# The even layer behind its projection: prompt scores first, GLA and attention steps alternated on three engines

## The diff under test

TensorE's `token_rows`, `gla`, `gla_rstd` and `attention` become one function that holds the same steps in another order; ScalarE and VectorE get matching orders. Banks and some buffers move, with the waits that go with them. All other functions stay. The core of the diff (the moved steps that are left out are unchanged but for their banks; `gla_heads` is the output copies, the squares and the tanh, `gla_root` the square root, `gla_norm` the mean, its reciprocal and the silu product):

```diff
-        gB = view(RB, l_at, B_PAIRS, T)
-        gdm = view(RB, l_at + 640, B_PAIRS, T)
-        gdl = view(RB, l_at + 1280, B_PAIRS, T)
+        gB = view(RA, 6400, B_PAIRS, T)
+        gdm = view(rs, 0, B_PAIRS, T)
+        gdl = view(rs, 640, B_PAIRS, T)
+        o_squares = view(RB, bd_at, 4 * T)
...
-            step = (64, 128, 256, 256)[b]
-            return PS[:, (0, 512, 1024, 0)[b]:(0, 512, 1024, 0)[b] + 4 * step]\
-                .rearrange("p (a c) -> p a c", a=A_PAIRS)[:, :, 0:CH * (b + 1)]
+            at, step = ((2048, 64), (2560, 128), (3072, 256), (3072, 256))[b]
+            return PS[:, at:at + 4 * step].rearrange("p (a c) -> p a c", a=A_PAIRS)[:, :, 0:CH * (b + 1)]
+
+        turn_banks = [[3], [4], [3, 4], [3, 4]]
+        value_banks = (5, 6, 5, 5, 5)
+        sample_banks = (6, 7, 0, 1)
 
         def pt_slot(b):
...
-                token_rows()
-                gla()
-                attention()
+                gla_and_attention()
...
+            def token_rows(name, banks_, src, done):
+
+                for i, bk in enumerate(banks_):
+                    if bk in (4, 5):
+                        pe.wait_ge(s["l_done"], bk - 3)
+                    rows = P if i < 2 else TS
+                    for p in range(4):
+                        ins = tr(bank(bk)[0:rows, p * P:(p + 1) * P], pr[:, src + p, i * P:i * P + rows], ident[:, :])
+                    ins.then_inc(s[name + "tr"], 1)
+
+            def gla_and_attention():
...
+                def gla_outputs():
+                    pe.wait_ge(s["abd_ready"], 1)
+                    pe.wait_ge(s["sg_ready"], 1)
+                    pe.wait_ge(s["bds_ready"], 3)
+                    for u in range(10):
+                        p, c = divmod(u, NCH)
+                        mm(PS[:, u * P:(u + 1) * P], vp[:, u, :], km_bd[:, p, c, :], start=True, stop=False)
+                        ins = mm(PS[:, u * P:(u + 1) * P], Sg(c if c < 4 else 5)[:, p, :], qe_bd[:, p, c, :],
+                                 start=False, stop=True)
+                    ins.then_inc(s["go_pe"], 1)
+
...
                 def scores(b):
-                    if b == 3:
-                        pe.wait_ge(s["l_done"], 2)
                     if b == 0:
                         pe.wait_ge(s["bias_in"], 32)
+                        pe.wait_ge(s["q_ready"], 8)
+                        pe.wait_ge(s["k_ready"], 4)
+                        pe.wait_ge(s["gate_used"], 1)
+                    if b == 3:
+                        pe.wait_ge(s["abd_ready"], 1)
+                        pe.wait_ge(s["pv_evac"], 2)
...
                 def turn(b):
                     if b == 0:
-                        pe.wait_ge(s["gnormed"], 1)
+                        pe.wait_ge(s["vk_evac"], 2)
                     pe.wait_ge(s["p_ready"], b + 1)
                     if b in (2, 3):
                         pe.wait_ge(s["pt_evac"], b)
...
                 def values(b):
                     pe.wait_ge(s["pt_evac"], b + 1)
+                    if b == 1:
+                        pe.wait_ge(s["abd_ready"], 1)
                     if b in (2, 3):
-                        pe.wait_ge(s["pv_evac"], b - 1)
+                        pe.wait_ge(s["pv_evac"], 2 * b - 3)
...
+                def scores_sample():
+                    pe.wait_ge(s["l_done"], 4)
+                    for p in range(A_PAIRS):
+                        if p == 2:
+                            pe.wait_ge(s["gnormed"], 1)
+                        mm(bank(sample_banks[p]), flip, biasT[:, p, 0:PAST], start=True, stop=False)
+                        mm(bank(sample_banks[p]), qbd[:, 4, p, :], kcT[:, p, :], start=False, stop=True)
+                    for p in range(A_PAIRS):
+                        mm(bank(2)[:, p * 64:(p + 1) * 64], flip, biasT[:, p, PAST:NK_S], start=True, stop=False)
+                        ins = mm(bank(2)[:, p * 64:(p + 1) * 64], qbd[:, 4, p, :], pr[:, T_K + p, TP:T],
+                                 start=False, stop=True)
+                    ins.then_inc(s["qk_pe"], 1)
 
...
                 scores(0)
                 scores(1)
                 scores(2)
-                gla_rstd()
-                scores(3)
+                pe.wait_ge(s["ev_evac"], N_EV)
+                token_rows("v", (0, 1, 2), T_V, s["vtr"])
+                token_rows("k", (3, 4, 5), T_K, s["ktr"])
+                value_turns()
+                key_turns()
+                gla_scores()
+                gla_updates()
                 turn(0)
                 turn(1)
                 values(0)
                 values(1)
                 turn(2)
+                gla_outputs()
+                scores(3)
                 values(2)
+                gla_sums()
                 turn(3)
-                scores_sample(0)
+                gla_spread()
                 values(3)
-                scores_sample(1)
+                scores_sample()
                 turn_sample(0)
...
                 exps(0)
+                rows_out("v", vtok, 0, 0)
+                rows_out("v", vtok, 1, 1)
+                rows_out("v", vtok, 2, 2)
                 exps(1)
+                rows_out("k", ktok, 0, 3)
+                rows_out("k", ktok, 1, 4)
+                rows_out("k", ktok, 2, 5)
+                sc.wait_ge(s["vp_pe"], 1)
+                copy(vp, PS[:, 0:1280].rearrange("p (u e) -> p u e", e=P)).then_inc(s["vk_evac"], 1)
                 exps(2)
-                sc.wait_ge(s["ob_ready"], 4)
+                sc.wait_ge(s["kl_pe"], 1)
+                copy(kl_bd, PS[:, 1536:2816].rearrange("p (a c e) -> p a c e", a=2, e=P)).then_inc(s["vk_evac"], 1)
                 turned(0)
                 turned(1)
                 turned(2)
+                gla_heads()
                 exps(3)
+                gla_root()
                 turned(3)
                 exps_sample(0)
...
                 logits(0)
                 logits(1)
+                ve.wait_ge(s["zero"], 3)
+                bds(kl_bd, T_KB, gdl, 1).then_inc(s["bds_ready"], 1)
                 logits(2)
-                gla_out()
+                bds(km_bd, T_KB, e_mid_n, 2)
+                ve.wait_ge(s["g_exps"], 3)
+                stt(qm, pr[:, T_QB:T_QB + 2, :], B_K ** -0.5, gdm, ALU.mult, ALU.mult).then_inc(s["bds_ready"], 1)
                 probs(0)
+                bds(qe_bd, T_QB, e_b, 4, B_K ** -0.5).then_inc(s["bds_ready"], 1)
                 probs(1)
+                gla_masked()
                 probs(2)
-                logits(3)
+                gla_states()
                 heads_out(0)
                 heads_out(1)
+                logits(3)
+                heads_out(2)
+                gla_norm()
                 probs(3)
-                heads_out(2)
+                gla_out()
                 heads_out(3)
                 logits_sample(0)
```

More of the change, by code:

```diff
@@ new lines, in gla_and_attention, with value_turns, key_turns, gla_scores @@
+            def gla_and_attention():
+                def value_turns():
+                    pe.wait_ge(s["vtok_evac"], 3)
+                    for u in range(10):
+                        p, c = divmod(u, NCH)
+                        ins = tr(PS[:, u * P:(u + 1) * P], vbx[:, p, c, :], ident[:, :])
+                    ins.then_inc(s["vp_pe"], 1)
+                def key_turns():
+                    pe.wait_ge(s["bds_ready"], 1)
+                    pe.wait_ge(s["ktok_evac"], 3)
+                    for u in range(10):
+                        ins = tr(PS[:, 1536 + u * P:1536 + (u + 1) * P], kl_bd[:, u // NCH, u % NCH, :], ident[:, :])
+                    ins.then_inc(s["kl_pe"], 1)
+                def gla_scores():
+                    pe.wait_ge(s["bds_ready"], 2)
+                    pe.wait_ge(s["l_done"], 3)
+                    for u in range(10):
+                        p, c = divmod(u, NCH)
+                        ins = mm(PS[:, 3072 + u * CH:3072 + (u + 1) * CH], km_bd[:, p, c, :], qm[:, p, c * CH:(c + 1) * CH],
+                                 start=True, stop=True)
+                    ins.then_inc(s["ga_pe"], 1)
+                def gla_updates():
+                    pe.wait_ge(s["vk_evac"], 2)
+                    for u in range(10):
+                        ins = mm(PS[:, u * P:(u + 1) * P], kl_bd[:, u // NCH, u % NCH, :], vp[:, u, :], start=True, stop=True)
+                    ins.then_inc(s["su_pe"], 1)
+                def gla_outputs():
+                    pe.wait_ge(s["abd_ready"], 1)
+                    pe.wait_ge(s["sg_ready"], 1)
+                    pe.wait_ge(s["bds_ready"], 3)
+                    for u in range(10):
+                        p, c = divmod(u, NCH)
+                        mm(PS[:, u * P:(u + 1) * P], vp[:, u, :], km_bd[:, p, c, :], start=True, stop=False)
+                        ins = mm(PS[:, u * P:(u + 1) * P], Sg(c if c < 4 else 5)[:, p, :], qe_bd[:, p, c, :],
+                                 start=False, stop=True)
+                    ins.then_inc(s["go_pe"], 1)
+                def gla_sums():
```

(125 more changed lines are left out.)

## What the kernel has to compute

```python
q, k, v, qi, ki, wi, qb, kb, vb, rb, ab = _split(h @ w_in, EVEN_SIZES)
# (A) attention, 8 heads of 64, for a query block and the selected keys
logits = jnp.einsum('bqhd,bqkhd->bhqk', qb, k_sel).astype(jnp.float32) * (hd ** -0.5)
logits = logits + jnp.transpose(bias, (0, 3, 1, 2))
logits = jnp.where(ok[:, None], logits, -jnp.inf)
p = jax.nn.softmax(logits, axis=-1).astype(v.dtype)
return jnp.einsum('bhqk,bqkhd->bqhd', p, v_sel)
# (B) GLA, 4 heads, key 64, value 128, for a chunk
o_inter = jnp.einsum('bhcd,bhde->bhce', qc * jnp.exp(b), S)
a = jnp.einsum('bhtd,bhsd->bhts', qc * jnp.exp(b - b_mid), kc * jnp.exp(b_mid - b))
a = jnp.where(causal, a, 0.0)
o = o_inter + jnp.einsum('bhts,bhse->bhte', a, vc)
S_new = jnp.swapaxes(jnp.exp(b_last), -1, -2) * S + jnp.einsum('bhcd,bhce->bhde', kc * jnp.exp(b_last - b), vc)
# together
o_b = _rmsnorm(o_b.astype(h.dtype), gla_norm).reshape(bsz, L, B_VW) * jax.nn.silu(rb)
out = jnp.concatenate([o_a.reshape(bsz, L, A_W), o_b], axis=-1) @ w_out
```

## The kernel as it stood

| what | value |
| --- | --- |
| median of 3 runs | 1524.82 us (1523.91 to 1530.11) |
| profiled execution, its own time | 1526.01 us |
| span of its profile | 1524.3 us |
| granted TensorE clock, mean over the span | 0.973 |
| TensorE, VectorE, ScalarE, GpSimd busy | 1449.0, 879.6, 603.9, 355.6 us |
| last matmul of the even projection begins | 382.81 us |
| first output projection matmul of the even layer | 474.97 us |

### Profiler output for the unedited kernel

How to read it: one execution, slowest core, us unless ns; L and a number is a source line. 1 busy time by engine, 2 the same in 40 slices (tenths; PEclk the granted TensorE clock), 3 DMA queues, 4 the chain that set the end, 5 groups by cost and what they waited for, 6 DMA issues and landing times.

```text
span 1524.3 us, 25479 instructions
## 1 busy us (share of the span) xinstructions
PE 1449.0 (95%) x9830; PEld 1411.2 (93%) x9830; DVE 879.6 (58%) x1388; ACT 603.9 (40%) x990; POOL 355.6 (23%) x341
## 2 busy tenths in 40 slices
PE   5999998999698999999999999999999989999997
PEld 5999997999677999999999999988999879999997
DVE  4666653477455666655666655667564355666641
ACT  5333323446424433332433332557432544333321
POOL 3000024666103400002100003638565243000000
PEclk9999999999888999999999999989999999999999
DMA  6655950343301355685265585122121222555650
GB/s 179 166 139 160 275 149 16 118 129 119 117 1 56 107 145 161 161 221 132 83 165 138 157 226 140 56 83 84 56 84 56 86 84 57 164 159 144 180 152 34
DMA packets 323307, 188.21 MB, mean 123 GB/s; under 512 B 10874, under 2 KB 320632, under 8 KB 323244
## 3 DMA queue, kind: packets, MB, share of 16 engines
q1 hardware_dynamic: 321088, 181.95, 43.2%
q0 software_dynamic: 1568, 5.29, 1.2%
q10 hardware_dynamic: 588, 0.12, 0.0%
HBM read 183.22 MB, written 4.11 MB: 123 GB/s over the span
## 4 chain that ended last, share of the span: by engine, by line
PE 88%; DVE 5%; ACT 3%; issue 2%; POOL 1%; DMA 0%; ACTq 0%; SPq 0%
PE PS L588 20%; PE PS L589 20%; PE PS L590 20%; PE PS L673 2%; PE PS L675 2%; PE PS L674 2%; PE PS L692 2%; PE PS L1121 1%; PE PS L1099 1%; PE PS L694 1%; PE PS L693 1%; PE PS L646 1%; PE PS L647 1%; PE PS L648 1%; PE PS L1114 1%
## 5 line engine op out<-in xcount | busy, mean ns | idle before, releaser
L588 PE MATMUL PS<-h_hi,w_parts 128*128 128x320 f32 x1408 | 438.9, 312 | 7.7 <-DVE h_lo L1818 7.7
L589 PE MATMUL PS<-h_lo,w_parts 128*128 128x320 f32 x1408 | 436.8, 310 | 0.0
L590 PE MATMUL PS<-h_hi,w_parts 128*128 128x320 f32 x1408 | 436.7, 310 | 0.0
L588 PEld LDWEIGHTS PS<-h_hi,w_parts 128*128 128x128 f32 x1408 | 266.0, 189 | 9.5 <-issue 7.9
L589 PEld LDWEIGHTS PS<-h_lo,w_parts 128*128 128x128 f32 x1408 | 266.0, 189 | 0.4 <-issue 0.2
L590 PEld LDWEIGHTS PS<-h_hi,w_parts 128*128 128x128 f32 x1408 | 265.9, 189 | 0.0
L1267 ACT ACTIVATE w_parts<-gu 128x1024 fp32r<-128x1024 f32 x176 | 176.7, 1051 | 160.3 <-PE PS L590 159.5
L1806 DVE TENSOR_TENSOR w_parts<-gu,w_parts 128x1024 fp32r<-128x1024 f32 x176 | 209.0, 1229 | 16.7 <-ACT w_parts L1267 16.6
L588 PE MATMUL PS<-act_hi,w_parts 128*128 128x320 f32 x704 | 217.5, 309 | 0.0
L589 PE MATMUL PS<-act_lo,w_parts 128*128 128x320 f32 x704 | 217.5, 309 | 0.0
L590 PE MATMUL PS<-act_hi,w_parts 128*128 128x320 f32 x704 | 217.5, 309 | 0.0
(11 more groups left out here) (376 smaller groups left out, 2410.0 us busy)
## 6 DMA issues: line engine op xcount, KB each, us to landing
gu<-in_ffn_w_gate SPq DMA_DIRECT2D x88, 512.0 KB, 4.0
gu<-in_ffn_w_up SPq DMA_DIRECT2D x88, 512.0 KB, 5.2
dn<-in_ffn_w_down SPq DMA_DIRECT2D x32, 1408.0 KB, 7.1
gu<-in_od_w_in SPq DMA_DIRECT2D x32, 512.0 KB, 5.0
gu<-in_ev_w_in SPq DMA_DIRECT2D x26, 512.0 KB, 4.8
dn<-in_ev_w_out SPq DMA_DIRECT2D x4, 1024.0 KB, 5.5
dn<-in_od_w_out SPq DMA_DIRECT2D x4, 1024.0 KB, 5.1
RB<-bias_rows POOLq DMA_DIRECT2D x2, 576.0 KB, 7.9
```

The costliest lines, as they stand in the source:

```text
L588: mm(out, w_hi, hi, start=first, stop=False)
L589: mm(out, w_hi, lo, start=False, stop=False)
L590: return mm(out, w_lo, hi, start=False, stop=last)
```

## Measured

The edit saved 1.2% of the run time.

The changed kernel takes 1506.15 us (median of 4 executions, 1505.77 to 1512.63), the kernel before 1525.93 us in the same comparison. The ratio is 0.9882, with a 95% interval of 0.9866 to 0.9898. Run again later beside the experiments, the same kernel took 1512.34 us against 1527.07 us, a ratio of 0.9905 [0.9884, 0.9926]. Its eight executions fall into two groups, four at 1505.8 to 1506.9 us and four at 1512.2 to 1513.2 us, and which of them makes the median is chance. So the gain is 15 to 20 us. The ratios are estimated from the single executions, so they differ a little from the quotient of two medians. One of the 13 executions of the kernel before in this second comparison took 1799.91 us at a lower granted clock and is left out of the ratios.

What follows compares the result with a forecast made beforehand. The prediction took the order of dependent steps between input projection and sample tail to set the time, with no engine full. It summed 6 us of idle time and 5 us of clock to 11 us, predicting 1514 us, range 1508 to 1519 us.

Steps and rivals of the forecast that it cites:

- What bounds the stretch: Input projection's end to sample tail: no engine is full, dependent-step order sets the time, and everything behind waits for it.
- Idle time: TensorE between input projection and sample tail: 7.5 us of waits in place of 13.5, a gain of 6 us.
- The expected waits: Waits left on TensorE: 3.5 us before the value turns, 1 us around updates, 3 us before the fourth chunk's turn.
- the three old scores at 0.64: Scores of three chunks: 9.5 us at granted clock 0.64 becomes 6.1 us at full clock, right behind the dense projection.
- the gaps one by one: TensorE's idle places: 5.2 us before value turns, 3.7 state updates, 2.6 copy and squares, part of 3.3 normalised output.
- the tail at its length: The sample tail, behind 456.06 us, was claimed to keep its length.
- the clock term: Faster early scores at full clock, plus fewer gaps behind them, were counted as a gain of 5 us in all.
- The other side: Late exponentials or row copies stall both groups in in-order queues: 22 us of waits, old clock, 1533 us; no separate chance.
- the direction: Whole kernel: faster by over 0.5% was given 0.83, within 0.5% 0.14, slower by over 0.5% 0.03.

## Looking back

### Why the prediction was right in direction and too cautious in size

The main cause of the gain: in the stretch between the even projection and the sample chunk, independent steps of GLA and attention now fill each other's waits, and TensorE's clock stays up because of it. The stretch shrank by 16.35 us, from 73.25 to 56.90 us: 7.29 us less idle time and 9.06 us less time for the same matmuls. Four pieces at half clock before (21.7 us) became one of 6.6 us. By experiment two of the four hang on the gaps: with dummy products in three gaps of the old order the clock was 1.00 up to the sums of squares, where before it had twice been 0.50 for some 6 us.

- *What bounds the stretch.* The prediction said that no engine is full, that the order of dependent steps sets the time, and that all behind waits for it. That held: the shorter stretch came out in the time.
- *Idle time.* It counted 13.5 us of idle time going to 7.5 us, a gain of 6 us. Measured were 14.63 and 7.34 us, a gain of 7.3 us. The 13.5 us left out a wait of 1.14 us before the row transposes, which went away too. The expected waits were nearly the right ones: 3.5 us before the value turns, the transposes of the value rows (measured 1.65 us there and 1.76 us before the key turns), 1 us around the updates (0.44 and 0.24 us), 3 us before the fourth chunk's turn (3.20 us).
- *The clock, the term that was mis-sized.* It allowed 5 us in all, reasoned mainly from one piece, the three old scores at 0.64. That part came true: 9.54 us became 6.17 us at full clock, 3.4 us. For everything else 1.6 us were left, and 5.7 us were measured. The trace before holds four pieces at half clock; 391.6 to 397.4 and 405.0 to 411.4 us, where value turns, key turns, GLA scores and outputs ran, were left nearly uncounted. In all 9.06 us were measured in the stretch. The mean granted clocks give the same size as an estimate: each us at half clock holds half a us of lost work, so (1 - 0.84) times 73.25 less (1 - 0.94) times 56.90 is 8.3 us. That the clock costs time by itself was shown: the old order with only dummy products in three gaps took 1522.06 us against 1527.86 us, ratio 0.9947. The Trainium skill, in "TensorE: Matmul & The Clock Gate", section "What's actually happening", says that a gate passes all or half of the clock pulses, by how busy the array has been recently. The two levels are in this trace, and so is a fall at idle time: 0.50 from 405.00 to 411.40 us, over the end of the 3.71 us wait and the GLA outputs behind it.
- *The two halves are not a sum.* The prediction added up the gaps one by one. With the scores moved to the front alone the kernel showed no gain (ratio 1.0006); with the alternation (steps of GLA and attention by turns) and the first gap left open it gained 0.59%; with both, 0.95 to 1.18%. In the stretch this is 2.2, 6.1 and 16.35 us. The scores had been covering the square root ahead of the spread in their old place. Taken away from there, they left that place open (0.75 us of wait, and 4.64 us for the spread at half clock in place of 2.39 us) until the alternation refilled it. Where the rest of the difference between the sum and the whole comes from was not taken apart.
- *The code behind and the tail.* The prediction kept the tail at its length and had no term for the code behind it. The tail grew by 0.56 us. The unchanged code behind the first output projection was 3.96 us shorter in the profiled execution. TensorE was busy there for 1015.50 us in place of 1020.23 us with the same 7068 records: between the first and the last 10 us of that code its clock was at half in four places after and in seven before. This part is not settled as an effect of the change: among eight profiles with the same code there it took 1045.4 to 1058.5 us, and the changed kernel itself took over 5 us more in half of its executions. Only executions of the lower group were profiled, so where those 5 us lie is not shown. Which group makes the median decides whether it is about 1512 us, inside the range of 1508 to 1519 us, or 1506 us, below it. That side of the miss is chance; the clock term is not.
- *The other side.* Waits of the in-order queues, 22 us of them, would have made 1533 us. No run of the full change showed any of that size; the longest new wait in the stretch is 3.20 us.

So the direction and the idle time held; the step that failed is the clock term, 5 us forecast, 9.1 us measured in the stretch. Another 4 us lay behind the tail, in code whose time changes from execution to execution.

### What to carry to other kernels

Before moving work into a gap, ask what it covers where it stands: here a filler taken from one wait to another gained nothing until something else took its place, so interleave independent chains as a whole. Count idle time of TensorE twice, once as itself and once as the half-clock time around each gap, and look for that time in short windows over the whole stretch rather than in one line of matmuls. Not every half-clock piece hangs on a gap: one here came behind the same narrow products in every order. Where code that did not change moves by several us from execution to execution, a gain of a few us in it belongs to no one until it repeats.

### What the hardware showed that was not expected

- One fall of the clock followed the same work in every order, with a gap or without. The sums of squares are ten float32 products with one output column each. In all eight profiles, read in steps of 0.2 us, the clock went to the lower level 1.0 to 3.9 us after the first of them began. Before the change TensorE waited from 413.2 to 415.9 us, ran the sums at full clock, and was at half clock by 418.8 us, in the middle of busy matmuls, until 425.4 us. In the old order with that gap filled it still fell, to a mean of 0.71 between 412.35 and 424.11 us, with no idle time over 0.35 us since the key turns. In the new order with the wait behind the sums filled, the mean was 0.76 from 419.12 to 426.20 us with no idle time at all. So the gap is not what this fall needs. No run leaves the narrow products out or moves them, so that they bring it is likely and not shown.
- What such a fall costs depends on what stands under it. Before, TensorE was busy for all of the 6.60 us at half clock behind the sums; after, for 4.19 us of 6.60, since a wait lies there.
- Two gaps of 1.65 and 1.76 us with 1.31 us of work between them were followed by no fall (1.00 from 393.11 to 421.00 us in the changed kernel).
- A table load of ScalarE cost 1.28 us and no more. With the scores moved alone, the work ahead ended at 433.38 us, the load began at 433.40 us and the exponential behind it at 434.70 us. The Trainium skill, "ScalarE: Activation LUTs", section "What ACT_TABLE_LOAD costs", gives about 1283 ns for the load, which agrees, and a drain of about 1380 ns on top, which this trace shows neither ahead of the load nor behind it; the measurement decides here.
